# Memory projections of both layers at the program's start, sample steps redealt, and GpSimd sums in the stick-breaking stage

## The chip, the cores and the metric

One core of a Trainium2 chip. The metric is the device time of one execution of the whole program, in microseconds, median of the runs shown.

## What is computed

A trunk of two layers, for a prompt of 512 tokens and a sample group of 8 sequences with one new token each, in float32, model width 1024. Layer 0 mixes tokens by gated linear attention (GLA), layer 1 by stick-breaking attention. Each layer also attends into 256 memory tokens and ends with a gated convolutional FFN of width 2816. For the prompt group the memory's keys and values are projected in the call; the sample group has them in a cache, and its stick-breaking keys and values in pages.

```python
def mem_kv(mem, g_norm, w_kv, k_norm):
    kv = rmsnorm(mem, g_norm) @ w_kv
    mk = rmsnorm(kv[..., :MEM_WIDTH].reshape(B, N, MEM_HEADS, MEM_HEAD_DIM), k_norm)
    mv = kv[..., MEM_WIDTH:].reshape(B, N, MEM_HEADS, MEM_HEAD_DIM)
...
for i in range(DEPTH):
    h = rmsnorm(x, norm_mix[i])
    tok, mq, ... = gla_mixer(h @ w_in_gla[j], ...) if i % 2 == 0 else sb_mixer(h @ w_in_sb[j], ...)
    mk, mv = mem_kv(mem_prompt, mem_norm[i], w_mem_kv[i], mem_k_norm[i])
    x, c = layer_tail(x, tok, mq, mk, mv, ...)     # memory attention, w_out, conv FFN
...
# stick-breaking, per block of queries
log_fail = jnp.where(mask, jax.nn.log_sigmoid(-z), 0.0)
after = lax.cumsum(log_fail, axis=3, reverse=True) - log_fail
w = jnp.where(mask, jnp.exp(jax.nn.log_sigmoid(z) + after), 0.0)
```

`mem_kv` depends on nothing but the memory and weights, so both layers' calls can run at any time before they are used.

## The kernel before

**Dense work.** All weights of the prompt group go through a ring of two 1 MB panels (`wring`), 50 panels a layer (`PANELS`), four quarters each. For each quarter ScalarE copies a high part (`split`, L1481), GpSimd subtracts it for the low part (`low_part`, L1402, the operation at L1406), and TensorE multiplies both with the high and low parts of the activations: `fm_piece` (L508, matmuls at L524) or `token_panel` (L531, matmuls at L540, for memory and values). A piece is two quarters. The parts have two buffers, so a quarter's copy waits until the quarter two before it is used. `ahead` lets ScalarE run one piece ahead.

**Sample group.** Its work is cut in 92 sample steps (generators `samples` on TensorE, ScalarE and VectorE) that follow fixed tables: `S_AT` says how many steps run after the piece at each position, half of them at mid-piece (`sample_count`). Steps 0 to 20 are layer 0's projections, gates, the queries with their scores (`queries` on TensorE, `scores` on VectorE), the outer products and the state output (L718, 64 matmuls of one column); 21 to 31 memory attention and output, 34 to 55 FFN up, then down, and layer 1's projections with queries at steps 77 to 84. A `queries` step puts two queries, and the second waits until VectorE has read the first from bank 6. Weights and caches of the steps come over SP's queue into the four slots of `kring` and `vring`.

**Paged attention.** From `S_POS` on, 86 K/V steps are dealt by `KV_AT` over the pieces of the output projection, layer 0's FFN, layer 1's memory and layer 1's input projection. A step loads four pages of K and four of V, 1 MB each, over SP's queue; VectorE takes four passes of 1024 columns for a key group (L2339, L2344), TensorE eight narrow matmuls for a value group (L837) and, once per sample, the query (L846), which waits for all of the last sample's key groups.

**Order of the prompt group.** Start: all constants, rows of weights, memory and x are transposed on TensorE; squares from ScalarE are summed over partitions by TensorE (L483), first for the memory, then for x; then `memory_parts` and `norm_split` on VectorE and ScalarE (`whole`, L2065, and the low part, L2072). After that `mem_kv(0)` (8 pieces, positions 0 to 7), `in_projection_gla` (positions 8 to 23), `mem_prompt(0)` with sample steps at positions 32 to 36, `out_projection(0)`, `ffn(0)` (68 pieces), `mem_kv(1)` (8 pieces), `in_projection` (16 pieces), `sb_prompt`, `mem_prompt_sb`, `out_projection(1)`, `ffn(1)`. The normed memory for layer 1 is stored to `memD` by GpSimd and read back in the last FFN chunk, where VectorE applies the gain and, with ScalarE, makes the parts (`memory_high`, `memory_low`). The norm of layer 1's mixer is made under `mem_kv(1)`.

**Stick-breaking.** Per head: `scores` (L1114), VectorE's `evict` (L2679, L2683), ScalarE's three passes of 1280 columns (L1540 to L1542), VectorE's `softplus` (L2689), then `suffix_sums`: for each key block a `tri` matmul (L1127) and, for every later block, an `ones` matmul into the same bank (L1130); VectorE subtracts (L2704), ScalarE exponentiates (L1981), TensorE multiplies with the values (L1143).

Each engine runs its own list in order, and every wait holds what is behind it.

## Time and profile before

| | |
|---|---|
| runs | 1740.37, 1741.76, 1744.62 us, median 1741.76 |
| profiled execution | 1740.73 us, its span 1739.0 |
| granted TensorE clock over the span | 0.943 |

```profile
PE 1578.8 (91%) x9377; PEld 1224.8 (70%) x9377; DVE 754.9 (43%) x1056; ACT 613.9 (35%) x1053; POOL 543.3 (31%) x464
...
PE   6679998996888999999999879999798999999997
...
DVE  2560031126377766767777794026423231221121
...
PEclk9877999877898999999999989998999999999999
DMA  8564899644463889897997987631011322232222
```

The first line gives each engine's busy time and its share of the span. The others cut the span in 40 slices of 43.5 us: the busy share in tenths, the granted TensorE clock in tenths of full speed, and the busy share of the DMA engines. PE is TensorE, DVE VectorE, ACT ScalarE, POOL GpSimd, SP the queue that issues most DMAs.

### The profile page before, as it was taken

Reading aid. Unit: us, or ns where it says so; the run is one execution under the profiler, and the core shown is the slowest. Engines: PE = TensorE matmul, PEld = TensorE weight load, DVE = VectorE, ACT = ScalarE, POOL = GpSimd, SP = SyncE. Lnnn points to the kernel's source line nnn. Section 1 sums busy time; section 2 is a strip of 40 time slices with the busy share of each in tenths; the row PEclk is TensorE's granted clock in tenths of the full one; section 3 lists DMA queues with packets and bytes.
Section 4 is the critical chain, followed back from the end, with each engine's and each line's share of the span. In section 5 each row is a group of like instructions: output and inputs, shape, how many; then the busy total and the mean of one; then the engine's idle time right before and its main releaser. Section 6 shows DMA issues by size and latency. Waiting matters only on the chain.

```text
span 1739.0 us, 25234 instructions
## 1 busy us (share of the span) xinstructions
PE 1578.8 (91%) x9377; PEld 1224.8 (70%) x9377; DVE 754.9 (43%) x1056; ACT 613.9 (35%) x1053; POOL 543.3 (31%) x464
## 2 busy tenths in 40 slices
PE   6679998996888999999999879999798999999997
PEld 4456665664566676777766546666588999999996
DVE  2560031126377766767777794026423231221121
ACT  3412233223233341343235343246433442342341
POOL 1211222210133333333333344320022444444443
PEclk9877999877898999999999989998999999999999
DMA  8564899644463889897997987631011322232222
GB/s 258 178 209 132 267 355 294 210 140 137 138 219 114 258 290 335 304 306 257 325 357 249 319 287 262 214 121 49 1 40 59 98 91 80 98 98 86 85 86 91
DMA packets 242994, 325.95 MB, mean 187 GB/s; under 512 B 13110, under 2 KB 160192, under 8 KB 242676
## 3 DMA queue, kind: packets, MB, share of 16 engines
q1 hardware_dynamic: 145800, 215.89, 37.3%
q10 hardware_dynamic: 94752, 100.67, 17.6%
q0 software_dynamic: 2320, 7.78, 1.2%
q8 instruction: 75, 1.23, 0.3%
q14 instruction: 47, 0.39, 0.1%
HBM read 315.48 MB, written 8.99 MB: 187 GB/s over the span
## 4 chain that ended last, share of the span: by engine, by line
PE 76%; DVE 11%; ACT 5%; DMA 3%; issue 3%; SPq 2%; POOL 1%; ACTq 0%; DVEq 0%; POOLq 0%
PE PS L524 51%; PE PS L540 4%; PE PS L837 2%; PE PS L567 2%; PE PS L483 2%; PE PS L473 2%; DVE prod L2339 1%; DVE scr L2065 1%; DVE scr L2344 1%; DVE hl_r L2072 1%; SPq L1282 1%; PE PS L585 1%; PE PS L599 1%; PE PS L1114 1%; PE PS L718 1%
## 5 line engine op out<-in xcount | busy, mean ns | idle before, releaser
L1406 POOL TENSOR_TENSOR parts<-wring,parts 128x512 fp32r<-128x512 f32 (+1 forms) x400 | 518.4, 1297 | 1139.8 <-ACT parts L1479 1139.7
L524 PE MATMUL PS<-hh_r,parts 128*128 128x260 f32 (+1 forms) x2880 | 722.5, 340 | 13.9 <-DVE hl_r L2072 11.5
L524 PEld LDWEIGHTS PS<-hh_r,parts 128*128 128x128 f32 x2880 | 496.6, 192 | 105.5 <-issue 49.0
L1479 ACT ACTIVATE parts<-wring 128x512 fp32r<-128x512 f32 (+1 forms) x400 | 248.4, 623 | 848.5 <-PE PS L524 724.9
L524 PE MATMUL PS<-hl_r,parts 128*128 128x260 f32 (+1 forms) x1440 | 463.8, 335 | 0.0
L524 PEld LDWEIGHTS PS<-hl_r,parts 128*128 128x128 f32 x1440 | 276.7, 192 | 27.3 <-issue 1.7
L524 PE MATMUL PS<-E_r,parts 128*128 128x260 f32 (+1 forms) x1584 | 259.9, 323 | 5.1 <-issue 3.1
L524 PEld LDWEIGHTS PS<-E_r,parts 128*128 128x128 f32 x1584 | 226.2, 189 | 43.9 <-issue 21.6
L2339 DVE TENSOR_TENSOR prod<-kring,PS 128x1024 f32<-128x1024 f32 x128 | 150.2, 1214 | 29.9 <-DMA kring<-cache_sb_k 29.9
L2344 DVE TENSOR_REDUCE scr<-prod 128x16 f32<-128x1024 f32 x128 | 149.7, 1212 | 0.0
L2572 DVE TENSOR_TENSOR xT<-xT,PS 128x512 f32<-128x512 f32 (+1 forms) x64 | 44.2, 690 | 202.0 <-PE PS L524 202.0
L2602 DVE SCALAR_TENSOR_TENSOR scr<-scr,cv 128x512 f32<-128x512 f32 x44 | 34.0, 774 | 146.5 <-ACT scr L1901 146.2
L2617 DVE TENSOR_TENSOR scr<-scr,PS 128x512 f32<-128x512 f32 (+1 forms) x44 | 30.4, 690 | 127.3 <-ACT scr L1912 127.1
L540 PE MATMUL PS<-parts,E_r 128*128 128x512 f32 x192 | 60.7, 466 | 20.2 <-POOL parts L1406 17.1
L837 PE MATMUL PS<-vring,scr 128*32 128x512 f32 x512 | 69.1, 612 | 9.3 <-DMA vring<-cache_sb_v 8.0
L540 PEld LDWEIGHTS PS<-parts,E_r 128*128 128x128 f32 x192 | 40.8, 224 | 37.2 <-issue 18.1
L483 PE MATMUL PS<-sq,ones 128*128 128x512 f32 (+2 forms) x120 | 52.8, 556 | 5.8 <-ACT sq L1508 4.7
L540 PE MATMUL PS<-parts,hh_r 128*128 128x512 f32 x128 | 43.4, 405 | 0.4 <-ACT E L1479 0.4
L1479 ACT ACTIVATE scr<-PS 128x512 f32<-128x512 f32 (+2 forms) x58 | 34.0, 587 | 19.0 <-PE PS L922 14.4
L599 PE MATMUL PS<-ident,zS 128*128 128x128 f32 x128 | 20.9, 314 | 20.4 <-DVE prod L2139 13.8
L2434 DVE SCALAR_TENSOR_TENSOR E<-E,cv,rstd 128x512 f32<-128x512 f32 x8 | 6.0, 752 | 75.4 <-ACT rstd L1525 75.3
L483 PEld LDWEIGHTS PS<-sq,ones 128*128 128x128 f32 x120 | 21.7, 202 | 21.2 <-ACT sq L1508 9.7
(305 smaller groups left out, 1454.5 us busy)
## 6 DMA issues: line engine op xcount, KB each, us to landing
vring<-cache_sb_v SPq DMA_DIRECT2D x256, 256.0 KB, 4.0
kring<-cache_sb_k SPq DMA_DIRECT2D x256, 256.0 KB, 4.0
wring<-w_ffn_up ACTq DMA_DIRECT2D x44, 1024.0 KB, 5.2
wring<-w_ffn_down ACTq DMA_DIRECT2D x16, 1024.0 KB, 5.5
kring<-w_ffn_up SPq DMA_DIRECT2D x12, 1024.0 KB, 10.2
vring<-w_ffn_up SPq DMA_DIRECT2D x10, 1024.0 KB, 9.3
wring<-w_in_gla ACTq DMA_DIRECT2D x8, 1024.0 KB, 7.0
wring<-w_out ACTq DMA_DIRECT2D x8, 1024.0 KB, 5.3
```

What stands on the lines that cost most here:

```text
L473: last = tp(PS[0:m, B.b, c:c + k], src, ident[0:k, 0:k])
L483: last = mm(PS[:, banks[c].b, 0:w], ones[:, :], sq[:, pl.sq % 2, o:o + w], start=(k == 0), stop=(k == nk - 1))
L524: last = mm(PS[:, bank + c, 0:w], parts[:, q, a, P * k:P * k + P], x[:, k0 + kk, o:o + w], start=(q == 0 and k == 0 and a == 0 and x is sr ...
L540: last = mm(PS[:, b, :], x[:, k0 + h, P * t:P * t + P], parts[:, n % 2, a, :], start=(first and h == 0 and a == 0 and x is src[0]), stop=( ...
L567: last = mm(PS[32 * (k % 4):32 * (k % 4) + 32, b, 0:PCOL], src[:, k0 + k, :], w[:, k, :], start=(first and k < 4), stop=(last_ and k >= nk ...
L599: last = mm(PS[:, 6, P * h:P * h + P], mq[:, h, b:b + 1].to_broadcast((P, P)), ident[:, :], start=True, stop=True)
L837: last = mm(PS[32 * jj:32 * jj + 32, 6, :], wsb[:, g, :], vring[:, g % 2, jj, :], start=(g == 0), stop=(g == KGROUPS - 1))
L1406: gp.tensor_tensor(part_as(n, 1, src, w), src, part_as(n, 0, src, w), ALU.subtract).then_inc(wlo_ok, 1)
L1479: return fn(dst, src, ACT.Copy)
L2339: products.append(steps.mark(tt(prod[:, 2 * c:2 * c + 2, :], kring[:, n % 2, 2 * c:2 * c + 2, :], PS[:, 4:5, :].to_broadcast((P, 2, 512)), ...
L2344: last = v.tensor_reduce(zs[:, :, o:o + 2].rearrange("p h g -> p g h"), prod[:, 2 * c:2 * c + 2, :].rearrange("p a (h d) -> p a h d", h=SB ...
L2572: tt(x, x, dense_view(i, cols), ALU.add).then_inc(dense_free[b], 1)
```

## The change

Layer 1's `mem_kv` moves ahead of layer 0's, to the very start, so positions grow by 8 before the output projection (`S_POS` 45, `EARLY` 32) and fall by 8 behind it. The memory is the first DMA and the first two panels follow; its norm is a row sum from ScalarE's square of untransposed tokens, applied before the transposes. x is transposed inside the first memory pieces and its norm spread over partitions by four matmuls against a diagonal. Layer 1's keys and values are stored, and read back into `memB` before `sb_prompt`. `S_AT` and `KV_AT` are dealt anew; a `queries` step becomes `query`, one or two with a `rows` step between; `kdiag` is made after the last score. In `sb_prompt` GpSimd adds the later blocks (three sums of 128 columns a head), and the `ones` matmuls read those sums.

```diff
-S_AT = [2, 2] + [3] * 6 + [4] * 9 + [5] + [3] * 5 + [2] + [0] * 8 + [2, 3, 2, 2, 3]
-S_POS = 37
+S_AT = [0] + [2] * 7 + [2] * 8 + [4] * 8 + [3, 4, 3, 2, 2, 2, 1, 1] + [0] * 8 + [2, 3, 2, 2, 3]
+S_POS = 45
+EARLY = 32
 KV_STEPS = 9 * 7 + 23
-KV_AT = [1] * 8 + [1, 1, 1, 0] * 3 + [1] * 4 + [1] * 8 + [1, 1, 1, 0] * 4 + [1] * 8 + [1, 1, 1, 0] * 3 + [1] * 8 + [1, 0] * 4 + [1] * 12 + [1] * 4
+KV_AT = [1] * 8 + [1] * 16 + [1] * 8 + [1] * 4 + [1, 1, 1, 0] * 3 + [1] * 8 + [1, 1, 1, 0] * 3 + [1] * 8 + [1] * 12 + [1] * 4
...
# TensorE
+            def after_memory_piece():
+
+                p = cursor.pos
+                if 1 <= p < 5:
+                    x_unit(2 * p - 2)
+                    x_unit(2 * p - 1)
+                if p == 5:
+                    pe.wait_ge(row2_in, 64)
+                    tr_unit(B4, "cv2", [(NCC * l, rows2[l]) for l in range(2)])
+                if p in (5, 7):
+                    l = p // 2 - 2
+                    pe.wait_ge(prev_in, 32)
+                    tr_unit(B6, ("prev", l), [(16 * f, prows[l][:, P * f:P * f + P]) for f in range(NF)])
+                if p == 6:
+                    pe.wait_ge(diag_ok, 1)
+                    B4.put(pe, "rx")
+                    for t in range(TT):
+                        last = mm(PS[:, 4, P * t:P * t + P], ones[:, :], sq[:, 0, P * t:P * t + P], start=True, stop=True)
+                    last.then_inc(B4.full, 1)
+                if p == 8:
+                    mem_keys(1, (B4, B6))
+                after_piece()
...
-                queries(0, zS[:, 8:12, :], 0)
+                query(0, zS[:, 8:12, :], 0)
                 yield
                 rows(6, hS, 5)
                 sums(4, True)
-                yield
-                queries(0, zS[:, 8:12, :], 1)
+                query(0, zS[:, 8:12, :], 1)
+                yield
+                query(0, zS[:, 8:12, :], 2)
                 yield
...
-                    for kc in range(TT):
+                    for kc in (3, 1, 2, 0):
                         w = SEQ - P * kc
                         o = 2048 + SBO[kc]
-                        last = mm(PSf[:, o:o + w], tri[:, :], x[:, SBO[kc]:SBO[kc] + w], start=True, stop=(kc == TT - 1))
-                        for k2 in range(kc + 1, TT):
-                            w2 = SEQ - P * k2
-                            last = mm(PSf[:, o + P * (k2 - kc):o + P * (k2 - kc) + w2], ones[:, :],
-                                      x[:, SBO[k2]:SBO[k2] + w2], start=False, stop=(k2 == TT - 1))
+                        mm(PSf[:, o:o + w], tri[:, :], x[:, SBO[kc]:SBO[kc] + w], start=True, stop=(kc == TT - 1))
+                    pe.wait_ge(sby_ok, h + 1)
+                    y = sby[h % 4]
+                    for kc, c, src in ((2, 1, x[:, SBO[3]:SBO[3] + P]), (1, 1, x[:, SBO[2]:SBO[2] + P]), (1, 2, y[:, 0:P]),
+                                       (0, 1, x[:, SBO[1]:SBO[1] + P]), (0, 2, y[:, P:3 * P])):
+                        o = 2048 + SBO[kc] + P * c
+                        last = mm(PSf[:, o:o + src.shape[1]], ones[:, :], src, start=False, stop=(c == TT - 1 - kc or src.shape[1] > P))
...
+            mem_kv(1)
             mem_kv(0)
             in_projection_gla()
             mem_prompt(0)
             cursor.pos = S_POS
             out_projection(0, PROMPT)
             ffn(0, PROMPT)
-            mem_kv(1)
             in_projection()
...
# SP
+            sp.dma_start(memtok, I["mem_prompt"][0].rearrange("(t p) n -> p t n", p=P)).then_inc(mem_in, 16)
...
-                if pos == S_POS + 57:
-                    sp.wait_ge(piece_done, 80)
-                    sp.wait_ge(memd_st, 16)
-                    for a in range(2):
-                        sp.dma_start(flat2(memR1[a]), memD[:, 1024 * a:1024 * a + 1024]).then_inc(memd_in, 16)
+                if pos == S_POS + 80:
+                    sp.wait_ge(tail_st, 112)
+                    sp.dma_start(memB[:, :], memD).then_inc(memd_in, 16)
...
# GpSimd
+            def later_sums(h):
+
+                x, y = sbt[h % 4], sby[h % 4]
+                pool.wait_ge(spr_ok, h + 1)
+                if h >= 4:
+                    pool.wait_ge(r_done, h - 3)
+                steps.link(gp.tensor_tensor(y[:, 0:P], x[:, SBO[2] + P:SBO[2] + 2 * P], x[:, SBO[3]:SBO[3] + P], ALU.add))
+                gp.tensor_tensor(y[:, P:2 * P], x[:, SBO[1] + P:SBO[1] + 2 * P], x[:, SBO[2]:SBO[2] + P], ALU.add)
+                gp.tensor_tensor(y[:, 2 * P:3 * P], x[:, SBO[1] + 2 * P:SBO[1] + 3 * P], y[:, 0:P], ALU.add).then_inc(sby_ok, 1)
...
# VectorE
             def mix_in():
                 base = 2 * PANELS
-                for i in range(24):
-                    if i < 4:
-                        norm_split(2, 3, lambda k: c_mix(1, k), PROMPT, (2 * i, 2 * i + 1))
-                    memory_keys(1, i)
-                    if i == 13:
-                        keys_out(1, B5)
+                norm_split(2, 3, lambda k: c_mix(1, k), PROMPT)
+                for i in range(8, 24):
                     if i == 23:
                         values_out(base + i)
                     if i >= 20:
                         query_gains(1, i - 20)
-                    at(S_POS + 76 + i)
+                    at(S_POS + 68 + i)
...
+            for t in range(MT):
+                ts(memtok[:, t, :], memtok[:, t, :], s_mem[:, t:t + 1], None, ALU.mult).then_inc(memn_ok, 1)
...
# ScalarE
+            for t in range(MT):
+                last = fn(flat2(memR)[:, D * t:D * t + D], memtok[:, t, :], ACT.Square, accum_out=s_mem[:, t:t + 1])
...
```

## Rows read from the trace of the kernel before

**Rows 1.** Busy time by stage: from:to, length, busy (x instructions) per engine, clock, DMA

```profile
50.00:148.80 98.80, 76.05 (x468) 57.41 (x468) 51.54 (x87) 25.67 (x53) 20.94 (x16) 0.76 0.59 192
...
513.00:1002.60 489.60, 460.82 (x2117) 327.88 (x2116) 347.45 (x402) 185.04 (x302) 175.99 (x143) 0.97 0.84 283
1002.60:1050.20 47.60, 36.14 (x148) 22.92 (x146) 46.12 (x43) 20.03 (x36) 23.33 (x18) 0.89 0.76 259
```

**Rows 2.** Timeline, 0 to 70 us: start, us, engine, line, operation, count [idle before <-releaser]

```profile
30.43 2.29 DVE L2747 TENSOR_TENSOR E<-E,rstd 128x2048 f32<-128x2048 f32 x1 [6.32 <-ACT rstd L1525]
...
45.78 1.89 ACT L1479 ACTIVATE E_r<-scr 128x2048 fp32r<-128x2048 f32 x1
...
50.10 4.57 PE L540 MATMUL PS<-parts,E_r 128*128 128x512 f32 x12 [3.05 <-issue]
...
60.14 0.25 ACT L1556 ACTIVATE ss<-PS,eps 128x8 f32<-128x8 f32 x1
...
61.31 2.93 PE L540 MATMUL PS<-parts,E_r 128*128 128x512 f32 x6 [6.52 <-POOL parts L1406]
```

**Rows 3.** Timeline of TensorE, 60 to 150 us

```profile
67.12 1.07 PE L567 MATMUL PS<-kring,hS 128*32 128x256 f32 x16
...
89.21 2.07 PE L599 MATMUL PS<-ident,zS 128*128 128x128 f32 x8 [3.20 <-DVE prod L2139]
90.94 2.91 PE L540 MATMUL PS<-parts,E_r 128*128 128x512 f32 x6
...
120.07 1.97 PE L704 MATMUL PS<-vS,scr 8*64 8x128 f32 x16 [1.21 <-DVE scr L2168]
...
134.89 13.99 PE L718 MATMUL PS<-zS,scr 64*128 64x1 f32 x64 [1.60 <-ACT s L1479]
```

**Rows 4.** TensorE's waits, 0 to 145 us: total, times, longest

```profile
PE PS L599 <- DVE prod L2139: 8.6, 4, 3.2
```

**Rows 5.** DMA issues: target, source, queue, count, KB each, median us to landing

```profile
scr<-mem_prompt SPq DMA_DIRECT2D x1, 1024.0 KB, 5.2
```

**Rows 6.** GpSimd's groups by shape: count, busy us, mean ns, idle before

```profile
L1406 POOL TENSOR_TENSOR parts<-wring,parts 128x512 fp32r<-128x512 f32 x368 | 485.7, 1321 | 1086.2 <-ACT parts L1479 1086.1
L1406 POOL TENSOR_TENSOR parts<-wring,parts 128x384 fp32r<-128x384 f32 x32 | 32.7, 1025 | 53.6 <-ACT parts L1479 53.6
```

**Rows 7.** Timeline, 55 to 64 us

```profile
59.79 3.15 POOL L1406 TENSOR_TENSOR parts<-wring,parts 128x512 fp32r<-128x512 f32 x2 [18.96 <-ACT parts L1479]
...
61.72 1.36 DVE L2755 TENSOR_TENSOR wgp<-wgd,wgp 128x128 fp32r<-128x128 f32 x1
```

**Rows 8.** Timeline of TensorE over layer 1's memory pieces, 1000 to 1052 us

```profile
1007.28 3.05 PE L540 MATMUL PS<-parts,E_r 128*128 128x512 f32 x12
...
1019.71 4.76 PE L540 MATMUL PS<-parts,E_r 128*128 128x512 f32 x12 [5.24 <-POOL parts L1406]
```

**Rows 9.** Timeline of TensorE, 150 to 190 us: from step 21 to a piece

```profile
153.74 0.30 PE L617 MATMUL PS<-ident,s 32*128 32x32 f32 x2
...
187.24 0.48 PE L524 MATMUL PS<-hh_r,parts 128*128 128x512 f32 x1
```

**Rows 10.** Timeline of TensorE around the start of layer 0's FFN

```profile
512.48 1.02 PE L483 MATMUL PS<-sq,ones 128*128 128x512 f32 x2
...
540.56 2.05 PE L846 MATMUL PS<-ident,qcol 128*128 128x128 f32 x8 [5.38 <-DVE scr L2344]
```

**Rows 11.** Waits, 600 to 700 us: total, times, longest

```profile
DVE prod L2339 <- DMA kring<-cache_sb_k: 10.2, 4, 4.5
...
PE PS L837 <- DMA vring<-cache_sb_v: 3.3, 1, 3.3
```

**Rows 12.** Chain of waits, 1195 to 1235 us: start, us, what

```profile
1213.15 2.38 PE PS L1143 x16
...
1216.58 1.30 PE PS L1130 x6
...
1230.01 2.37 PE PS L1143 x16
```

More of the change, by code:

```diff
@@ L278, in build @@
         sbt = [ringF[:, SBW * p:SBW * p + SBW] for p in range(4)]
+        sby = [ringF[:, 4 * SBW + 384 * p:4 * SBW + 384 * p + 384] for p in range(4)]
         sb_even = hhf[:, 4 * TOK:4 * TOK + SBW]
@@ L592, in column_sums, with query @@
                 mm(PS[:, 6, 0:src.shape[1]], ones[:, :], src, start=True, stop=True).then_inc(B6.full, 1)
-            def queries(l, mq, g):
-                for b in (2 * g, 2 * g + 1):
-                    B6.put(pe, ("qb", l, b))
-                    for h in range(4):
-                        last = mm(PS[:, 6, P * h:P * h + P], mq[:, h, b:b + 1].to_broadcast((P, P)), ident[:, :], start=True, stop=True)
-                    last.then_inc(B6.full, 1)
+            def query(l, mq, b):
+                B6.put(pe, ("qb", l, b))
+                for h in range(4):
+                    last = mm(PS[:, 6, P * h:P * h + P], mq[:, h, b:b + 1].to_broadcast((P, P)), ident[:, :], start=True, stop=True)
+                last.then_inc(B6.full, 1)
             def score_columns(l):
@@ L777, in samples @@
                 pe.wait_ge(s_h, 5)
[L778 removed]
+                query(1, zS[:, 8:12, :], 0)
                 yield
@@ L1321, in _ @@
             r, kn, vn = 4, 0, 0
-            for pos in range(S_POS + 100):
+            for pos in range(S_POS + len(KV_AT)):
                 while r < S_PANELS and sample_position(S_PANEL_STEP[r - 4]) <= pos:
@@ L1430, in _ @@
                         sb_stores()
[L1431 to L1436 removed]
+                        for q in range(SBH):
+                            later_sums(q)
+                if g == 5:
+                    B4.read(pool, ("mk", 1, 0))
+                    B6.read(pool, ("mk", 1, 1))
+                    memory_out(1, mem1_st)
+                    pool.dma_start(memD, memB[:, :]).then_inc(mem1_st, 16)
+                if l == 0 and j == 6:
+                    memory_out(0, mem_st)
                 if j == 48:
@@ L1809, in mix_in @@
                 base = 2 * PANELS
-                for i in range(24):
+                hi_split(2, PROMPT)
+                for i in range(8, 24):
                     if i >= 20:
@@ L2194, in samples @@
                 ev(3, kS[:, 0:PCOL])
-                results_read(dve, 4)
+                yield
+                score(0, 0)
+                yield
+                ev(4, vS[:, 0:PCOL])
+                score(0, 1)
+                yield
+                score(0, 2)
+                yield
+                ev(5, vS[:, PCOL:2 * PCOL])
+                score(0, 3)
+                yield
+                score(0, 4)
+                yield
+                ev(6, zS[:, 4:6, :])
+                score(0, 5)
+                yield
+                score(0, 6)
+                yield
+                ev(7, zS[:, 6:8, :])
+                score(0, 7)
                 for b in range(NB):
@@ L2352, in _ @@
             made.groups = 0
+            made.scores = 0
             def paged():
@@ L2624, in ffn @@
                     for k in range(KD):
-                        if c == 2 and l == 0 and k == 0:
-                            dve.wait_ge(memd_in, 32)
-                            for q in range(KD):
-                                last = ts(memH[:, q, :], memR1[q // 4][:, q % 4, :], c_mem(1, q), None, ALU.mult)
-                            last.then_inc(memh_ok, 1)
                         add_piece(l, "ffn", base + i, i, k, cols)
-                        if c == 2 and l == 0 and k == 1:
-                            memory_low(0)
                         if k == 1:
@@ L2760, in _ @@
             ffn(0, PROMPT)
-            memory_low(1)
             for b in range(4):
```

462 lines of the change are left out of this document (239 added, 223 removed).

## The prediction

> **What bounds the kernel now.** I read the windows by stage first. TensorE is busy nearly throughout, but not evenly: from 50 to 148.8 us it works 76.1 of 98.8 us at a mean granted clock of 0.76, and before that hardly on anything dense, while it works 460.8 of 489.6 us in layer 0's FFN [rows 1]. From 1276 us on nothing is touched. So a change can win where TensorE waits or runs at half clock (the first 150 us), where the work on it is badly packed (1002.6 to 1050.2 us), and in the stick-breaking stage; elsewhere TensorE's own work sets the time.
>
> Then the timeline of the start. The reader is to see that the first dense matmuls run at 50.1 us, and that the next ones wait until 61.31 us for GpSimd's low parts, since ScalarE's copy for them stands behind the norm's work [rows 2]. Then the timeline to 150 us: a half of a memory panel (6 matmuls) takes 2.91 us at the lower clock; the pair of sample queries waits up to 3.20 us for VectorE; the 64 narrow matmuls of L718 start at 134.89 us and run until the first piece at 148.8 us, in a stretch of low clock [rows 3]. Queries wait 8.6 us in all before 145 us, in four waits [rows 4].
>
> **Part 1, the start.** The memory now lands first: its DMA takes 5.2 us from issue to landing [rows 5], so from issue at 0.8 us it is there at about 6. The norm no longer goes over TensorE's column sums, so it needs: two squares of 1024 columns on ScalarE, at half of the 2048-column row's 1.89 us each, 2.1 with their fixed part [rows 2]; Ln and Exp on a few columns, 0.25 us each, 0.5 [rows 2]; two VectorE scalings of 1024 columns, half of 2.29 us each, 2.3 [rows 2]; a first transpose, gain, copy, and second round of the two banks, about 4.5; high half 1.0, split 0.6 and GpSimd's 1.3 [rows 6]. Sum 6.0 + 2.1 + 0.5 + 2.3 + 4.5 + 2.9 = 18.3; the second half waits for the second `split`, which ScalarE issues last, so I count dense work from 20 us. Bound from both sides: 17 if these overlap, 28 if the queue behind `x_prompt` is as slow as now.
>
> Layer 1's eight pieces then hold 16 halves x 1.5 us (12 matmuls take 3.05 us at full clock, [rows 8]) = 24.4 us. Beside them stand the moved transposes (x, second constants, `prev`: some 11 us as now), and 14 sample steps of TensorE work, 18.6 us (seven `rows` at 1.07, the rest sums, queries and small ones at 0.3 to 1.2) [rows 3]. I add 8 us for waits between engines that the trace can't show. So layer 0's projection starts at 20 + 24.4 + 11 + 18.6 + 8 = 82. It has again 24.4 us of halves, 2.1 of key transposes, steps 14 to 29 at 33 us with L718 at full clock and 40 at half (36.5 taken), and waits of 7 us: the outer products still wait 1.2 us apiece [rows 3], and `kdiag`, moved behind the last score, adds 2.5. The input projection's first piece starts at 82 + 24.4 + 2.1 + 36.5 + 7 = 152.
>
> Now it starts at 148.8, with layer 1's pieces not done and nine steps fewer. Those nine steps (21 to 29) cost, from 153.74 to 187.24 us, 33.5 less five halves of 2.95, one key transpose of 1.0 and step 30 of 1.5 = 16.3 us [rows 9]. **Gain of the start: 148.8 + 16.3 - 152 = 13 us**, bounds 0 and 28 (each wait gone and the clock full). The split queries are in this: each puts a half or a `rows` step between two queries, and the 8.6 us of [rows 4] go. In `mem_prompt(0)` they do nothing, since five scores instead of four fall into it, each two VectorE passes of 1024 columns: I count the stretch from 152 to the output projection at zero, bounds -6 and +6.
>
> **Part 2, the projection leaves its old place.** Now its eight pieces take from 1002.6 to 1050.2 us, 47.6 us for 24.4 us of matmuls, since the chain copy, low part, matmul stalls, once for 5.24 us [rows 8]. All of it goes. What it covered comes out: layer 1's norm. The same chain stands bare before layer 0's FFN: the output projection's last piece ends at 512.6, and the FFN's first two pieces, whose k are paced by VectorE's splits, end at 540.56 - 5.38 = 535.2, where unpaced they take 11.6 us (half a piece is 2.9) [rows 9, 10]. So the gap is 535.2 - 11.6 - 512.6 = 11 us. Here VectorE has a key group in front of the split (four passes of 1024 columns, half of the 2.29 us each with their fixed part some 1.2, [rows 2]) against some 2.9 us of ScalarE's norm, so 2 more: 13. The four K/V steps in the old stretch and six zeros instead of ten in the FFN part mean four more steps among FFN pieces, 1.0 us of TensorE each: +4. The 1.26 us bubble at the key transposes goes with their 1.2 us: -2.4.
>
> The denser deal costs more than that. All-ones positions move 2 MB of pages and 0.5 MB of weights each; at a pace of 5.8 + 1.0 us that asks for some 340 GB/s, against 283 GB/s and a DMA share of 0.84 over the stage now [rows 1]. Where the deal is all ones already, VectorE waits 10.2 us for K pages and TensorE 3.3 for V pages in 100 us [rows 11]. There are eleven more such positions with V work (75 us): +4 on TensorE, and +2 where queries of the next sample wait for a late key group. VectorE's gains and low parts for the memory in the last FFN chunk (`memory_low`, eight scalings) go: -4, half taken, -2. **Gain of part 2: 47.6 - 13 - 4 - 6 + 2 + 2.4 = 29 us**, bounds 14 (the denser deal costs 15 more) and 33.
>
> One wait is added on SP at S_POS + 80 (`tail_st`, then 1 MB): V pages are queued behind it, but GpSimd issues the stores of the tails some eight positions, 50 us, before. GpSimd's stores after panel 5 hold low parts for 3 issues of 0.8 us, under pieces that carry two steps: nothing.
>
> **Part 3, GpSimd sums.** The columns of `ones` matmuls fall from 1280 to 768 a head; the six matmuls of 384, 256 and 128 columns, 768 in two passes, take 1.30 us, so 512 are 0.87 us [rows 12]. The stage repeats every 16.86 us for two heads (from 1213.15 to 1230.01) and the chain runs through one head's sums, its scores, VectorE, ScalarE and back; TensorE idles only 0.7 us of it [rows 12]. So a pair gains 0.87, not 1.7; the last two heads, which stand bare, gain both. Heads 0 and 1: 2.0 (the first sums run at half clock), pairs 2.6, last two 1.7, less 1 for the new wait: **5 us**, bounds 0 and 7. GpSimd's three sums of 128 columns take about 0.5 us each, from its rows of 512 and 384 columns [rows 6], and sums are asked for 5 us after the softplus that frees them, so they are covered.
>
> Here a rule speaks against the edit. GpSimd's low parts ran from 59.79 to 62.94 us as 3.15 us for two, and VectorE's 128-column subtraction inside that stretch took 1.36 us [rows 7], where 2048 columns take 2.29 [rows 2]. The Trainium skill, SBUF — State Buffer, "SBUF: two separate sides", says that a VectorE operation with two SBUF inputs and a GpSimd one exclude each other for a whole instruction; by that rule, with which this row agrees, the three sums could hold VectorE in the loop for 1.5 us a head and make part 3 zero. VectorE's next operation there reads PSUM and waits for TensorE anyway, so I leave the sum as it is.
>
> **Sum.** 13 + 29 + 5 = 47 us. Against the profiled execution (span 1739.0, its time 1740.73): 1693.7. The median of the runs is 1.0 above that execution, so **1694.7**, say 1695. The kernel's measurement can tell 0.3%, 5 us, from no change.
>
> **Rivals.**
> - The start gives nothing. In-order ScalarE and VectorE, which now also square, copy and split for x between sample steps, replace the idle time by small waits, and layer 0's stage starts at 165, not 152. For it: 22.8 us of idle already between 50 and 148.8 with steps at this density [rows 1]. Time 1695 + 13 = 1708. Against: 24 us of dense halves now stand between the steps that wait. Chance 0.17.
> - The FFN stretch becomes bound by pages and VectorE. For it: VectorE has 4.9 us of a key group and 2.3 of a gate piece against TensorE's 6.8 per position. It costs 15 more: 1710. Against: 0.84 DMA share. Chance 0.13.
> - The start does better: the clock stays at its upper level and the waits vanish. 13 to 15 us more: 1681. Chance 0.17.
> - Slower than before: TensorE stays at the lower of its two levels (1.2 of 2.4 GHz) through both projections, since it is interrupted by VectorE and ScalarE at each step. The clock was already at 0.76 on average there [rows 1]. Halves grow from 1.5 to 2.91 [rows 3, 8]: 32 x 1.4 = 45 us, and the steps and transposes, some 65 us, by 35 (the outer products took 1.97 and L718 13.99 there): 1695 + 80 = 1775. It decides above 60% of this stretch at the lower level. Chance 0.02.
> - GpSimd's sums do not bring what they say (the loop is bound by ScalarE and VectorE, or blocked): 1695 + 5 = 1700. It can join any of the others, and its chance, 0.15, is within theirs.
>
> **Chances.** The forecast has 0.51. The range 1678 to 1714 takes in the rivals but the slow one and the joint case of both bad ones. Faster by over 0.3%: 0.97; within: 0.01; slower: 0.02.
>
> **What would show it.** Right: first dense matmuls near 20 us; no L599 wait over 1 us before 145 us; the input projection's first piece near 152 us; no dense pieces on `E_r` after the FFN but a gap of 11 to 13 us before the first piece of `in_projection`; a two-head period near 16.0 us. Wrong: dense start after 28 us, a granted clock under 0.7 in both projections, or waits for pages over 15 us in the first FFN chunk.

## The result and the profile after

The changed kernel takes 1712.8 us, median of 4 runs (1706.1 to 1715.7), beside 1742.8 for the kernel before in the same group (1740.4 to 1744.6): a ratio of 0.984, interval 0.982 to 0.987, so 28 us (23 to 32) faster; the two medians by themselves are 30 apart. The forecast was 1695 us with a range of 1678 to 1714. It had the sign and missed the size: 47 us were promised and 28 came. Applied to the kernel before, the ratio gives 1715, just above the range.

The profiled execution took 1715.3 us, its span 1713.5. The busy time by stage; columns are from:to, length, then busy us and instructions of PE, PEld, DVE, ACT, POOL, the granted clock, the DMA share and GB/s:

```profile
19.40:81.00 61.60, 53.71 (x362) 38.89 (x363) 30.87 (x41) 26.11 (x55) 23.05 (x17) 0.92 0.75 232
81.00:167.60 86.60, 69.19 (x367) 50.50 (x366) 42.55 (x70) 22.42 (x42) 22.37 (x19) 0.74 0.66 211
167.60:458.60 291.00, 253.44 (x1683) 167.77 (x1679) 78.57 (x171) 93.73 (x192) 48.39 (x43) 0.89 0.68 218
458.60:1013.30 554.70, 519.99 (x2367) 370.12 (x2367) 393.15 (x441) 199.40 (x326) 195.78 (x158) 0.97 0.83 280
1013.30:1027.40 14.10, 3.81 (x14) 0.83 (x12) 10.70 (x13) 5.10 (x8) 1.46 (x2) 0.80 1.00 360
1027.40:1111.80 84.40, 83.61 (x384) 57.58 (x388) 20.29 (x24) 24.64 (x44) 30.06 (x23) 0.97 0.63 210
1111.80:1250.40 138.60, 120.11 (x505) 76.82 (x501) 64.95 (x90) 71.12 (x105) 23.80 (x35) 0.90 0.14 49
```

They are layer 1's memory projection, layer 0's, the GLA stretch to the output projection, output projection and FFN of layer 0, the gap with layer 1's norm, `in_projection`, and the stick-breaking stage. The kernel before has the projection of layer 0 in the first line of [rows 1]; its other stages, cut in the same way:

```profile
148.80:460.20 311.40, 271.29 (x1748) 177.52 (x1747) 79.24 (x177) 95.19 (x194) 47.44 (x42) 0.88 0.66 213
460.20:1002.70 542.50, 513.72 (x2331) 368.58 (x2331) 380.07 (x434) 199.36 (x325) 195.54 (x158) 0.97 0.82 277
1002.70:1050.20 47.50, 36.04 (x148) 22.82 (x146) 46.12 (x43) 20.03 (x36) 23.23 (x18) 0.89 0.76 259
1050.20:1133.30 83.10, 81.84 (x392) 57.40 (x396) 13.03 (x15) 23.63 (x42) 32.27 (x26) 1.00 0.73 249
1133.30:1275.70 142.40, 124.37 (x522) 81.00 (x521) 65.49 (x90) 71.03 (x105) 13.11 (x11) 0.93 0.13 46
```

What the reader is to see: the output projection starts at 458.6 against 460.2, so **the whole start is worth 1.6 us** in this pair of profiles. From there to `in_projection` it takes 554.7 + 14.1 = 568.8 us against 542.5 + 47.5 = 590.0: **21.2 us**. `in_projection` gives 1.3 back, the stick-breaking stage wins 3.8 us. Sum 25.3, and the spans differ by 25.5.

A stage differs by some microseconds from one profile to the next, which the profiles of the runs below allow to measure. Six with the changed kernel's own start have the output projection at 457.2 to 460.4 us (mean 458.6), four with the old start at 456.2 to 460.2 (mean 457.6): **the start gives nothing that can be told from zero**, -1 us on average. From there to `in_projection`, ten profiles with the changed kernel's code and all pages take 562.1 to 569.7 us (mean 565.9), two of the old one 590.0 and 590.9: on average **24.5 us**, and the pair above lies at the low end.

The start as TensorE sees it, in the stretch where the old one had the waits of [rows 3, 4] (start, us, operation, [idle before <- releaser]):

```profile
89.51 1.64 PE L544 MATMUL PS<-parts,E_r 128*128 128x512 f32 x6
98.04 2.08 PE L602 MATMUL PS<-ident,zS 128*128 128x128 f32 x8 [6.90 <-DVE prod L2189]
99.77 2.91 PE L544 MATMUL PS<-parts,E_r 128*128 128x512 f32 x6
...
107.18 2.08 PE L602 MATMUL PS<-ident,zS 128*128 128x128 f32 x8 [3.85 <-DVE zS L2159]
108.91 2.35 PE L544 MATMUL PS<-parts,E_r 128*128 128x512 f32 x6
114.92 1.97 PE L711 MATMUL PS<-vS,scr 8*64 8x128 f32 x16 [3.66 <-DVE scr L2267]
```

And VectorE in the same time, the rows that belong to `norm_split(0)` (L2116 the scalings, L2123 the low parts) among those of the scores:

```profile
87.41 2.92 DVE L2116 SCALAR_TENSOR_TENSOR scr<-xT,cv,rstd 128x512 f32<-128x512 f32 x4
...
96.02 0.75 DVE L2116 SCALAR_TENSOR_TENSOR scr<-xT,cv,rstd 128x512 f32<-128x512 f32 x1
96.69 0.17 DVE L2159 COPY zS<-PS 128x16 f32<-128x16 f32 x1
96.77 1.21 DVE L2189 TENSOR_TENSOR prod<-kring,PS 128x1024 f32<-128x1024 f32 x1
...
103.97 3.08 DVE L2123 TENSOR_TENSOR hl_r<-scr,hh_r 128x512 fp32r<-128x512 f32 x4 [1.34 <-ACT hh_r L1520]
```

The split fills VectorE from 87.4 to 96.7 us. Only then come the product and its release of the bank, for which TensorE's next query has waited 6.90 us.

### The profile page after: what moved, and what is told of

It reads as the page before. It is cut to its first block, busy times and chain, and to the rows that moved or that the text cites. A ratio compares the mean times of both kernels' runs of the same rounds, so it can differ in the third digit from the quotient of the medians.

```text
span 1713.5 us, 25175 instructions
## 1 busy us (share of the span) xinstructions
PE 1554.6 (91%) x9337; PEld 1207.0 (70%) x9337; DVE 754.6 (44%) x1049; ACT 612.3 (36%) x1052; POOL 553.6 (32%) x488
## 4 chain that ended last, share of the span: by engine, by line
PE 69%; DVE 12%; DMA 6%; ACT 4%; SPq 4%; issue 3%; POOL 1%; ACTq 0%; DVEq 0%; POOLq 0%
PE PS L528 45%; PE PS L544 5%; DMA kring<-cache_sb_k 3%; PE PS L571 3%; SPq L1309 2%; DVE prod L2397 2%; PE PS L848 2%; DVE scr L2402 2%; PE PS L487 2%; DVE scr L2116 1%; DVE hl_r L2123 1%; SPq L1305 1%; DMA vring<-cache_sb_v 1%; PE PS L602 1%; PE PS L477 1%
## 5 line engine op out<-in xcount | busy, mean ns | idle before, releaser
L2397 DVE TENSOR_TENSOR prod<-kring,PS 128x1024 f32<-128x1024 f32 x128 | 150.2, 1215 | 36.9 <-DMA kring<-cache_sb_k 36.8
L848 PE MATMUL PS<-vring,scr 128*32 128x512 f32 x512 | 70.8, 626 | 16.6 <-DMA vring<-cache_sb_v 14.4
L487 PE MATMUL PS<-sq,ones 128*128 128x512 f32 (+1 forms) x88 | 39.6, 555 | 9.4 <-ACT sq L1549 8.6
L544 PEld LDWEIGHTS PS<-parts,E_r 128*128 128x128 f32 x160 | 35.7, 233 | 16.5 <-issue 8.0
L1520 ACT ACTIVATE scr<-PS 128x512 f32<-128x512 f32 (+2 forms) x58 | 34.0, 587 | 18.1 <-PE PS L956 13.6
L602 PEld LDWEIGHTS PS<-ident,zS 128*128 128x128 f32 x128 | 20.6, 242 | 26.6 <-DVE prod L2189 11.3
```

What stands on the lines that cost most here:

```text
L487: last = mm(PS[:, banks[c].b, 0:w], ones[:, :], sq[:, pl.sq % 2, o:o + w], start=(k == 0), stop=(k == nk - 1))
L544: last = mm(PS[:, b, :], x[:, k0 + h, P * t:P * t + P], parts[:, n % 2, a, :], start=(first and h == 0 and a == 0 and x is src[0]), stop=( ...
L602: last = mm(PS[:, 6, P * h:P * h + P], mq[:, h, b:b + 1].to_broadcast((P, P)), ident[:, :], start=True, stop=True)
L848: last = mm(PS[32 * jj:32 * jj + 32, 6, :], wsb[:, g, :], vring[:, g % 2, jj, :], start=(g == 0), stop=(g == KGROUPS - 1))
L1520: return fn(dst, src, ACT.Copy)
L2397: products.append(steps.mark(tt(prod[:, 2 * c:2 * c + 2, :], kring[:, n % 2, 2 * c:2 * c + 2, :], PS[:, 4:5, :].to_broadcast((P, 2, 512)), ...
```

## The experiments

Each ratio is to the kernel before, in the same group of runs. The first run repeats the changed kernel, so that the next three have it beside them.

> The changed kernel itself, for the others of this group to be held against. All theories: 0.984 of the kernel before, about 1713 us.

Measured: 1713.3 us, 0.984 (0.981 to 0.987). `in_projection_gla` starts at 167.5 us, and at 166.9 to 167.6 in all six profiles with this start, so 2 us can be told apart at this point.

### The start

```diff
-S_AT = [0] + [2] * 7 + [2] * 8 + ...
+S_AT = [0] + [2] * 7 + [1, 0, 2, 2, 3, 3, 3, 2] + ...
```

> The changed kernel with the sample steps dealt [1, 0, 2, 2, 3, 3, 3, 2] instead of eight twos over layer 0's memory pieces, so that hardly a step stands where VectorE splits layer 0's norm (the first two of these pieces). Theory 1, the start gave nothing because VectorE's split stands ahead of the sample scores, and TensorE, which runs in order, waits for the products (6.90 and 3.85 us): these two waits go, layer 0's first in_projection piece starts 7 to 11 us earlier than 167.6, at 157 to 161, and the time falls by the same, to 1702 to 1706. Theory 2, the stretch is full of its own work at a low clock: the waits only move to the later, denser positions, the piece starts at 165 or later, and the time is 1710 to 1715.

Measured: 1714.6 us, 0.984 (0.982 to 0.987); `in_projection_gla` at 169.4 us, 2 later. TensorE's waits from 81 to 170 us (total, times, longest):

```profile
PE PS L589 <- DVE prod L2189: 4.1, 1, 4.1
...
PE PS L725 <- ACT s L1520: 2.7, 1, 2.7
PE PS L602 <- DVE prod L2189: 2.3, 1, 2.3
```

The 6.90 us wait shrank to 2.3, and 4.1 and 2.7 us stand elsewhere. Theory 2 as to the time. A likely reason, argued only: VectorE has the same work to do before the outer products can go.

```diff
+                    cw = 512 if l else 32
-                    tt(pr, ring[...], PS[:, 6:7, :] ...)
+                    tt(pr[:, :, 0:cw], ring[..., 0:cw], PS[:, 6:7, 0:cw] ...)
```

> The changed kernel; VectorE's products for the memory scores of layer 0's samples are made over 32 of 512 columns (the rest keeps old data), so each of the eight score steps is shorter by nearly one pass of 1024 columns, about 1 us. Theory 1, VectorE as a whole (scores, norm split and the rest) holds layer 0's memory stage: it is 34.5 of 39 us busy where the scores and the split meet, so up to 8 us go; the first in_projection_gla piece starts at 159 to 162 instead of 167.5, and the time is 1705 to 1708. Theory 2, TensorE's own work at the lower clock holds the stage: the waits for products go, but the piece starts at 165 to 168, time 1711 to 1714.

Measured: 1712.6 us, 0.985 (0.982 to 0.988); `in_projection_gla` at 163.5 us. Eight passes shorter by about 1 us win 4.0 us in the profile: between the theories, VectorE holds part of the stage. The time of the whole program shows no gain beside the changed kernel's 0.984.

Both edits together:

> The narrow score products (layer 0's sample scores made over 32 of 512 columns) together with the deal that keeps steps off the split. Alone, the first gave 163.5 us and the second 169.4 for the start of in_projection_gla (167.5 without). Theory 1, VectorE's sum of work is what holds the stage: 159 to 162. Theory 2, the later, denser steps at half clock cost what is won: 164 to 167.

Measured: 1707.6 us, 0.984 (0.980 to 0.987); 164.1 us. The deal adds nothing to the narrow scores (theory 2 as to the start). Then the steps went the other way:

```diff
-S_AT = [0] + [2] * 7 + [2] * 8 + ...
+S_AT = [0] + [3, 3, 2, 2, 2, 2, 2] + [0, 1, 2, 2, 3, 2, 2, 2] + ...
```

> The changed kernel with sample steps moved forward: [3, 3, 2, 2, 2, 2, 2] over layer 1's last seven pieces instead of seven twos, and [0, 1, 2, 2, 3, 2, 2, 2] over layer 0's instead of eight twos, so that two more scores run beside layer 1's pieces, where VectorE has room (20.8 of 31 us), and none beside the split. Theory 1, VectorE's load where scores and split meet holds the stage: in_projection_gla starts at 160 to 163 instead of 167.5, time 1706 to 1709. Theory 2, the chains of the steps and TensorE's low clock hold it wherever they stand: 165 to 169, time 1711 to 1715.

Measured: 1722.3 us, 0.992 (0.989 to 0.995), the only variant clearly slower than the changed kernel; `in_projection_gla` at 179.8 us, later than both theories said. Its largest wait from 19 to 169 us:

```profile
PE PS L602 <- DVE zS L2159: 10.5, 1, 10.5
```

One step put behind the whole split on in-order VectorE waits 10.5 us, and the dense halves that could have filled the time stand behind it on TensorE. With the steps in this order, the forecast's cover for the split was not there.

All pairs of queries and of VectorE's scores, in both layers, are put together again (VectorE also waits for the end of its own split ahead of `kdiag`):

```diff
                 query(0, zS[:, 8:12, :], 0)
+                query(0, zS[:, 8:12, :], 1)
                 yield
                 rows(6, hS, 5)
                 sums(4, True)
-                query(0, zS[:, 8:12, :], 1)
...
```

> The changed kernel with the sample queries in pairs again, as before. Theory 1, the split of the queries takes away waits for VectorE (8.6 us in the kernel before): the start gets 4 to 8 us longer, in_projection_gla at 171 to 175, time 1717 to 1721. Theory 2, VectorE's two passes for each score set the pace, and a query more or less in front changes nothing: 166 to 169, time 1712 to 1715.

Measured: 1711.4 us, 0.986 (0.982 to 0.990); 168.9 us. The pairs wait 11.0 us for products in four waits where the split ones wait 6.9 in one, but the zS wait of 3.9 is gone; the start is 1.4 us longer, and the time can't be told apart. So the split of the queries is worth 1.4 us at this point, not the 8.6 of [rows 4], and by the output projection, at 456.0 us here, nothing of it is left.

Now TensorE's own part. Of each half of a memory piece only the matmuls with the low part of the weights stay, and those that open a bank:

```diff
+                                if MEM0 <= j < MEM0 + 4 and a == 0 and not (first and h == 0 and x is src[0]):
+                                    continue
```

> The changed kernel with 4 of 6 matmuls left out of each half of the 16 memory pieces (low-part and high-part products; evictions, waits and sample steps stay). At full clock that takes 1.1 us off each of 32 halves, 17.6 us from each layer's eight pieces. Theory 1, TensorE's work fills both stages: layer 1's stage (19.4 to 81 us) and layer 0's (81 to 167.5) each fall by 15 to 20 us, in_projection_gla starts at 130 to 137. Theory 2, the stages are held by the steps' chains over VectorE and ScalarE and by the copies of the weights: each falls by under 10 us, and in_projection_gla starts after 147.

> The same cut on the kernel before. Theory 1 (TensorE's work): the first stage falls from 148.8 by 15 us or more, and layer 1's old place after the FFN from 47.6 to 30 to 33 us. Theory 2: the first stage falls by under 10, and the old place stays at 38 us or more, since the chain copy, low part, matmul and four K/V steps hold it.

Measured: the changed kernel 1708.8 us, 0.983 (0.979 to 0.988); the kernel before 1728.7 us, 0.994 (0.992 to 0.996). The first two lines are of the changed kernel, the last two of the kernel before:

```profile
19.60:78.40 58.80, 46.76 (x308) 31.29 (x309) 30.28 (x41) 26.31 (x55) 23.62 (x17) 0.80 0.78 246
78.40:157.60 79.20, 58.88 (x302) 40.12 (x300) 41.19 (x70) 22.53 (x42) 21.76 (x19) 0.68 0.67 211
```

```profile
47.40:135.50 88.10, 59.80 (x409) 43.03 (x409) 51.52 (x87) 25.52 (x53) 20.91 (x16) 0.73 0.66 215
988.60:1033.10 44.50, 27.51 (x86) 12.02 (x85) 43.65 (x42) 20.52 (x37) 25.88 (x17) 0.69 0.79 267
```

Work that would take 35 us at full clock (32 halves x 1.1) is gone from the changed kernel, and its stages fall by only 2.8 and 7.4 us; its time can't be told from the changed kernel's. Part is eaten by the clock: 0.80 and 0.68 instead of 0.92 and 0.74. Theory 2 for the changed kernel: chains over VectorE and ScalarE and the lower clock hold its start. The start of the kernel before lies between the theories. It lost 17.6 us of such work, and `in_projection_gla` starts at 135.5 us, 13.3 before 148.8 and 9 to 15 before the four profiles with the old start. So of the matmul time left out, the old start gave back 13 us of 17.6 and the new one 10 of 35: TensorE's own work held far less of the new start. In the old place 47.5 us became 44.5, so that stage was held by its chains, as the forecast said, and removing it rightly counted 47.6 and not the 24.4 of matmuls.

Last, the clock. 50 matmuls that nobody reads fill the three long waits (24 here, 14 ahead of the eighth query, 12 ahead of the outer products):

```diff
+                for q in range(24):
+                    mm(PS[:, 5, :], mem_his[0][:, 0, 0:P], mem_his[0][:, 0:2, :] ..., start=True, stop=True)
                 query(0, zS[:, 8:12, :], 6)
```

> The changed kernel with 50 matmuls of 128 x 512 that nobody reads, put where TensorE waits for VectorE in layer 0's memory stage: 24 ahead of the seventh query (6.9 us of waiting), 14 ahead of the eighth (3.85), 12 ahead of the outer products (3.66). At full clock they take 12.2 us, what the three waits last. Theory 1, these pauses are what brings TensorE down to its lower level, and the lower level is much of what the stage lost: clock over 0.9 between 100 and 150 us instead of 0.67, ten halves at 1.65 instead of 2.93 us, the 64 narrow matmuls near 6 us; in_projection_gla starts at 155 to 160 instead of 167.5, time 1702 to 1706. Theory 2, the level falls anyway (outer products and narrow matmuls count for little), or the steps wait for VectorE as long: 166 to 172, time 1713 to 1718.

Measured: 1706.7 us, 0.983 (0.981 to 0.986); `in_projection_gla` at 165.3 us. Of this run, and below it of the changed kernel:

```profile
100.00:113.00 13.00, 10.82 (x63) 8.18 (x61) 10.31 (x18) 4.86 (x8) 2.58 (x2) 1.00 0.89 308
113.00:145.00 32.00, 29.66 (x144) 24.88 (x145) 9.32 (x27) 5.51 (x10) 6.50 (x7) 0.57 0.40 138
```

```profile
100.00:114.50 14.50, 7.40 (x25) 5.96 (x24) 10.77 (x16) 4.85 (x8) 2.68 (x2) 0.62 0.65 237
114.50:148.00 33.50, 30.57 (x164) 24.92 (x164) 9.81 (x29) 5.51 (x10) 7.24 (x7) 0.60 0.43 148
```

With the waits filled the clock is 1.00 up to 113 us instead of 0.62, and then 0.57 all the same, while the outer products and the 64 narrow matmuls run. By the start this is nearly theory 2: the pauses account for some 2 us, and the 32 us at the lower level come anyway. The time comes close to theory 1's 1706, but its ratio, 0.983, can't be told from the changed kernel's 0.984. From 81 to 113 us VectorE is busy 28.2 of 32 us (26.3 in the changed kernel), so most likely it sets the pace there however TensorE passes the time.

### The FFN stretch

```diff
-                for jj in range(4):
+                for jj in range(2):
...
-                        pe.wait_ge(v_in[g % 2], 64 * (n // 2 + 1))
+                        pe.wait_ge(v_in[g % 2], 32 * (n // 2 + 1))
...
-                dve.wait_ge(k_in[n % 2], 64 * (n // 2 + 1))
+                dve.wait_ge(k_in[n % 2], 32 * (n // 2 + 1))
```

> The changed kernel, with only two of each group's four K pages and V pages loaded (the other two slots keep old data; all arithmetic is done). Theory 1, layer 0's FFN stretch of 502.7 us is held by transfers: the waits for V pages (14.4 us) go and the stretch falls to 480 to 488. Theory 2, it is held by VectorE's key groups and TensorE's steps: the waits for the page rings go but others take their place, and the stretch stays at 496 to 503.

> The same on the kernel before, whose FFN stretch took 489.6 us. Theory 1 (transfers): the stretch falls to 476 to 483, so that what is left between the two kernels is the four extra steps, about 4 us less 2 for the memory work that left. Theory 2: it stays at 485 to 490, and the difference to the changed kernel stays at 13.

Measured: 1688.8 us, 0.971 (0.969 to 0.974), and 1724.7 us, 0.992 (0.989 to 0.995). The stretches from the output projection on, first of the changed kernel (FFN, gap), then of the kernel before (FFN, memory pieces):

```profile
459.40:991.70 532.30, 512.85 (x2367) 366.82 (x2367) 394.17 (x442) 199.82 (x326) 196.66 (x158) 0.98 0.55 183
991.70:1000.40 8.70, 3.82 (x16) 0.95 (x14) 8.60 (x11) 5.10 (x8) 1.31 (x2) 0.91 0.71 241
```

```profile
456.30:984.90 528.60, 509.15 (x2331) 365.76 (x2331) 377.86 (x433) 199.62 (x325) 196.71 (x158) 0.98 0.54 179
984.90:1034.50 49.60, 37.01 (x147) 23.14 (x145) 48.38 (x46) 19.95 (x36) 23.77 (x18) 0.90 0.50 170
```

Theory 1 in both: the FFN stretches fall from 554.7 to 532.3 us and from 542.5 to 528.6. With half the page bytes the change wins 578.2 - 541.0 = 37.2 us from the output projection to `in_projection`, with all of them 21.2 in the first pair and 24.5 on average. **By the profiles the transfers take 13 to 16 us** of the gain. The times of the runs say less: with half the pages the two medians are 35.9 us apart, with all the change wins 28, so 8 us, and the intervals allow 0 to 15. What is left between the FFN stretches, 532.3 - 528.6 = 3.7 us, is about the four extra steps. The gap falls from 14.1 to 8.7 us (the ten profiles with all pages have 11.7 to 15.2). In the changed kernel the key group in front of the split waits for its pages, with half of them it doesn't:

```profile
1019.43 2.35 DVE L2397 TENSOR_TENSOR prod<-kring,PS 128x1024 f32<-128x1024 f32 x2 [3.36 <-DMA kring<-cache_sb_k]
```

The waits for pages, 455 to 1050 us, in the changed kernel:

```profile
DVE prod L2397 <- DMA kring<-cache_sb_k: 36.8, 18, 4.8
...
PE PS L848 <- DMA vring<-cache_sb_v: 14.4, 6, 4.5
```

With half the pages the first is this, and the second is not there:

```profile
DVE prod L2397 <- DMA kring<-cache_sb_k: 1.4, 2, 0.9
```

Of 14 windows of 40 us from 458 us on, this one of the changed kernel has the highest rate of transfers, 339 GB/s at a share of 0.96 (the gap of 14.1 us has 360 at 1.00):

```profile
658.00:698.00 40.00, 38.40 (x187) 26.73 (x186) 28.34 (x30) 9.67 (x16) 14.37 (x11) 1.00 0.96 339
```

Then the deal alone, on the kernel before:

```diff
-KV_AT = [1] * 8 + [1, 1, 1, 0] * 3 + [1] * 4 + ... + [1, 0] * 4 + [1] * 12 + [1] * 4
+KV_AT = [1] * 8 + [1] * 16 + [1] * 8 + [1] * 4 + ... + [0] * 8 + [1] * 12 + [1] * 4
```

> The kernel before with the K/V steps of the FFN stretch dealt as in the changed kernel (two zeros in three went) and none over layer 1's memory pieces, which stay where they were. Theory 1, the denser deal costs over ten us: FFN stretch 500 to 504 instead of 489.6, memory stretch 4 to 8 shorter than 47.6, in all 4 to 9 slower than before. Theory 2, the deal is nearly free and the 13 us come from the norm and other places: FFN stretch 492 to 495, in all 0 to 4 faster than before.

Measured: 1745.0 us, 1.0035 (1.0015 to 1.0055), 3 to 10 us slower. In the profile:

```profile
456.20:1012.30 556.10, 522.51 (x2367) 371.97 (x2367) 395.93 (x448) 199.74 (x327) 194.26 (x157) 0.97 0.82 281
1012.30:1058.80 46.50, 33.50 (x111) 19.63 (x109) 41.64 (x36) 18.70 (x33) 26.70 (x17) 0.89 0.59 205
```

The FFN stretch takes 556.1 us instead of 542.5, 13.6 more, nearly what the changed kernel takes. The memory pieces without steps win only 1.0 back, where theory 1 had 4 to 8. Theory 1 all the same, but the profiled execution took 1750.1 us, 5 above its median: by the runs' times the deal costs 3 to 10 us in all, its four steps included.

```diff
- ... + [1] * 8 + [1, 1, 1, 0] * 3 + [1] * 8 + [1] * 12 + [1] * 4
+ ... + [1] * 8 + [1, 1, 1, 0] + [1] * 8 + [1] * 6 + [0] * 2 + [1] * 12 + [1] * 4
```

> The changed kernel with two of the zeros of the K/V deal moved to the last two pieces of layer 0's FFN, so that VectorE has no key group in front of the split of layer 1's norm; as many steps stand before in_projection in both. Theory 1, the key group holds the split up: the gap before in_projection falls from 17 to 13 us, and the time by 3 to 5, to 1708 to 1710. Theory 2, the gap is the chain of the norm itself (squares, sums, root, splits), and the key group ran in its shade: gap 16 to 17, time 1712 to 1714.

Measured: 1714.6 us, 0.985 (0.983 to 0.988). The gap fell from 14.1 to 9.1 us, as theory 1 says, but the stretch before it grew from 554.7 to 558.7 (549.5 to 554.7 in the ten profiles), so `in_projection` came 1 us earlier after the output projection (567.8 instead of 568.8). What the key group gave free in front of the split, its steps took in a longer run of ones: the time is theory 2's.

### The sums

The change's order of `tri` and `ones` matmuls and `later_sums` are taken out of the changed kernel, and in the other run put into the kernel before:

```diff
-                        for q in range(SBH):
-                            later_sums(q)
...
-                    for kc in (3, 1, 2, 0):
+                    for kc in range(TT):
+                        last = mm(PSf[:, o:o + w], tri[:, :], ...)
+                        for k2 in range(kc + 1, TT):
```

> The changed kernel with the stick-breaking sums of before: TensorE adds all later key blocks, GpSimd none. Theory 1, the sums on GpSimd are covered and a pair of heads gains 0.87 us and more: the stage takes 112 us again instead of 107.9, the time is 4 to 5 us higher, 1717 to 1718. Theory 2, GpSimd's sums hold VectorE up by as much as they save: the time stays at 1712 to 1714 and VectorE's passes get shorter.

> The kernel before with GpSimd's sums alone. Theory 1: 4 to 5 us faster than before, 0.9975 of it, with a two-head period of 16.0 us against 16.86. Theory 2: within 1 us of before.

Measured: without them 1717.0 us, 0.986 (0.983 to 0.988), 3.7 above the changed kernel beside it, an amount that the intervals don't tell from zero; before with them 1733.1 us, 0.997 (0.995 to 0.999), 5 us faster. The stick-breaking stage, first without and then with:

```profile
1108.00:1252.20 144.20, 125.23 (x522) 80.42 (x521) 65.38 (x90) 71.08 (x105) 13.16 (x11) 0.92 0.13 47
```

```profile
1131.50:1272.60 141.10, 119.61 (x505) 76.59 (x505) 65.11 (x90) 71.00 (x105) 23.70 (x35) 0.90 0.13 46
```

144.2 against 138.6 on the changed kernel, 141.1 against 142.4 on the one before: 5.6 and 1.3 us in single profiles, 5 in the second pair's runs: theory 1 in both. VectorE's busy time stays at 65 us with or without, so GpSimd's sums don't lengthen VectorE's operations (theory 2 of the first run). They could hardly do it: in the changed kernel's profile all of them run while VectorE is idle or has an operation that reads PSUM, as here, and none beside one with two inputs in SBUF:

```profile
1168.40 1.48 DVE L2768 SCALAR_TENSOR_TENSOR sb_rows<-scr,sb_rows 128x1280 f32<-128x1280 f32 x1
1169.81 1.49 DVE L2783 TENSOR_TENSOR scr<-scr,PS 128x1280 f32<-128x1280 f32 x1
```

```profile
1169.96 0.46 POOL L1457 TENSOR_TENSOR sb_rows<-sb_rows 128x128 f32<-128x128 f32 x1 [6.31 <-DVE sb_rows L2768]
```

The chain of the changed kernel repeats as forecast:

```profile
1173.69 2.38 PE PS L1177 x16
1176.07 2.35 PE PS L1159 x8
...
1189.70 2.60 PE PS L1177 x5
```

A period of 16.0 us where [rows 12] had 16.86. The next two periods of this profile take 17.4 and 17.2 us, with matmuls at the lower clock level in them; the repeated run has 16.0 three times.

### Candidates

```diff
-KV_AT = [1] * 8 + [1] * 16 + ...
+KV_AT = [1 - (i in (20, 30, 40, 50, 60, 70)) for i in range(92)]
```

> The changed kernel with its six positions without a K/V step spread evenly over the FFN (every tenth, from 20 to 70). Theory 1, the pages are asked for faster than they come in the long runs of ones, and an even deal meets them: the FFN stretch falls from 554.6 us (from the output projection on) by 3 to 6, time 1707 to 1710. Theory 2, the whole stretch is at the rate of transfers whatever the deal, as in the run with two zeros moved to the end: 1712 to 1715.

Measured: 1707.9 us, 0.983 (0.980 to 0.986). The stretch to `in_projection` takes 566.3 us (556.2 + 10.1) instead of 568.8. The profiles of the other runs with the change's own K/V deal and all pages have 562 to 570 there, so no effect is shown.

> The same with the K/V deal whose six zeros are spread evenly, as a candidate to beat both kernels. If both gains are real and add, 8 to 12 us below the changed kernel: 1701 to 1705; if only the spread deal counts, 1708 to 1712.

Measured: 1708.5 us, 0.982 (0.980 to 0.984). It is clearly faster than the kernel before; beside the changed kernel's 0.984 (0.981 to 0.987) no candidate is proven better.

## Why the forecast was wrong, step by step

Two terms failed: the 13 us for the start, which gave nothing, and in part 2 the 6 us for the denser deal, for which the transfers took 8 by the runs' times and 13 to 16 by the profiles.

- **Dense work from 20 us**: 19.4. Right. **Layer 0's projection from 82 us**: 81.0. Right, the 8 us for unseen waits included (TensorE is idle 61.6 - 53.7 = 7.9 us).
- **Layer 0's stage, 82 to 152 us**: 81 to 167.6, 86.6 us instead of 70. Two steps failed. "Waits of 7 us" measured 17.4 (86.6 - 69.2): 6.9, 3.9, 3.7, 2.4 and less. The forecast had `norm_split(0)` hidden; it is 12.6 us of VectorE's queue (9.5 and 3.1), ahead of scores on which TensorE's next query waits, and VectorE most likely sets the pace up to 113 us. That it holds part of the stage is shown by the narrow scores (-4.0 us) and by the run with steps moved earlier (+12); that the split alone takes the 10 us was not isolated. And six halves in it ran wholly or partly at the lower clock: 17.0 us, where six at 1.65 are 9.9 and the sum had 1.5 apiece.
- **Gain of the start 13 us**: none. 148.8 + 16.3 = 165.1 stood against 167.6, and the GLA stretch, counted at 0 (-6 to +6), gave 4.1: 311.4 - 16.3 = 295.1 against 291.0. In all 1.6 us, and -1 by the means over all profiles. The rival "the start gives nothing" came true, with 0.17, and its mechanism too: small waits between in-order engines in place of idle time.
- **Split queries take 8.6 us of waits**: they are worth 1.4 us at `in_projection_gla` and nothing at the output projection. The waits changed their place, not their cause.
- **Part 2, 29 us**: 21.2 up to `in_projection`, less the 1.3 that this stage lost, since the forecast's terms for its key transposes and for the slower first piece lie in it: 19.9, and 23 by the means. The removal of 47.6, the norm gap and the four steps were right together: with half the pages 37.2 - 1.2 = 36.0 us were won, where the forecast without its 6 for the denser deal had 35. The failed step is that term: for "+4 on TensorE, +2 where queries wait" the profiles have 13 to 16 us, of which 6 to 8 fall in the norm gap, and the times of the runs 8. VectorE waits 36.8 us for K pages in the changed kernel, TensorE 14.4 for V pages. The forecast had also worked out the demand too low: its 2.5 MB (2.62 million bytes) in 5.8 + 1.0 us are 385 GB/s, not 340, while the changed kernel's profile has 339 in the busiest 40 us and 360 in the gap. At these rates such a position takes 7.3 to 7.7 us, 0.5 to 0.9 more than TensorE's 6.8, so eleven of them 5 to 10 us: an estimate from these numbers. The forecast costed them as if each page were late on its own. A likely reason, argued and not tried by itself: in a long run of ones a late page makes the next one late as well. The rival for this, 15 us more, came true only in part: part 2 fell 9 us short in the pair and 6 by the means. So the outcome is the first rival's 1708 and some of the second.
- **Norm gap 13 us**: 14.1 to the first matmul, and the first piece takes 9.3 us (1027.4 to 1036.7) where it took 5.8 before, so about 17.6. Part of it is the pages again: 8.7 to the first matmul with half of them.
- **Part 3, 5 us**: 3.8 in the profile, 5 as measured alone on the kernel before. The rule of the Trainium skill (SBUF — State Buffer, "SBUF: two separate sides"), by which GpSimd's sums could have blocked VectorE, made no difference here: VectorE is busy 65.0 us with them and 65.4 without. That doesn't speak against the rule, since no sum ran beside a VectorE operation with two inputs in SBUF; the forecast's reason for leaving it out held.
- **Slower rival**: the clock was 0.92 and 0.74 in the two stages, not at the lower level throughout.

In sum, for the pair: start 11.4 us short, part 2 with `in_projection` short by 9.1, part 3 by 1.2, together 21.7; the profiled execution is 21.6 above the 1693.7 of the sum. By the means over the profiles the start is 14 short, part 2 six, part 3 one: two thirds of the miss lie in the start.

## What to carry to other kernels

Before counting an engine's work as hidden, list all that stands in its queue between an operation and the one that releases the bottleneck: a norm's split is free beside matmuls only when no step of a second stream, on which the bottleneck waits, is queued behind it. Where a stretch already shows waits for transfers, set the bytes of a filled position against the highest rate that its busiest windows show, before costing late transfers one by one; loading half the bytes is a quick way to price it. Before a stage's gain of a few microseconds is read from one pair of profiles, look how far profiles of the same code differ there. And matmuls cut from, or dummy ones put into, a stage show whether TensorE sets its time.

## What the runs showed of the hardware that was not expected

- Two thirds of the memory matmuls left out lowered the granted clock of the start from 0.92 to 0.80 and from 0.74 to 0.68; work that stayed then took longer (the 64 narrow matmuls 14.0 us instead of 9.5). 35 us of full-clock work won 10 us up to `in_projection_gla`.
- Waits filled with matmuls nobody reads raised the clock of their stretch from 0.62 to 1.00 (2.4 GHz), but right behind it, under 8-row outer products and one-column matmuls, it was 0.57 with TensorE 93% busy (29.66 of 32.00 us). What lets it fall there was not tried.
